# Depthwise convolution on VectorE: slices of 32 tokens times 31 taps with a sum along the taps, in place of 31 steps a block

## The chip, the cores and the metric

The kernel runs on the 8 cores of one Trainium2 chip. The cores don't talk to each other: each computes 128 of the 1024 tokens and repeats what it needs of the rest. A time is device microseconds (us) of the slowest core. A core has five engines with a queue of instructions each: TensorE (PE in the profile, its weight loads PEld), VectorE (DVE), ScalarE (ACT), GpSimd (POOL) and SyncE (SP), which here only issues the loads of weights. Within an engine the order of the instructions is fixed; between engines they wait for each other with semaphores.

## The reference

Two layers of a transformer encoder with d_model 1024. Layer 0 is attention and a SwiGLU feed-forward network, layer 1 a Conformer convolution module and a feed-forward network. The change lies in the convolution module:

```python
h = x @ w_in + b_in                       # 1024 x 2048
h = h[..., :D] * sigmoid(h[..., D:])      # GLU
h = conv_general_dilated(h, dw[:, None, :], window_strides=(1,), padding=[(15, 15)],
                         feature_group_count=D) + dw_b   # each channel alone, 31 taps
h = layer_norm(h, ln_g, ln_b)             # over the 1024 channels
h = silu(h)
return h @ w_out + b_out
```

So an output of the convolution is `out[c, t] = dw_b[c] + sum over j of dw[j, c] * h[c, t + j - 15]`, with j from 0 to 30. The layer norm after it needs all 1024 channels of a token.

## The kernel before

All matrix products are done in float32 parts: a weight chunk of 128x1024 is loaded to one of 6 buffers (`raw`), ScalarE rounds it to `w_hi` (L804), and VectorE or GpSimd takes the remainder `w_lo = raw - w_hi` (L1088, L1435; every third item belongs to GpSimd). `high(until)` and `low(until)` are these steps up to an item, put by hand between the other work of an engine. SyncE loads item n only when the remainder of item n - 6 has been taken (L362), so a remainder that comes late makes a load come late, and ScalarE, whose queue is in order, stands at the rounding of that item. Rounded chunks lie in a ring of 13 slots.

The convolution module runs in this order. The input projection has 4 groups (11 to 14 in the count of the code, `g`), each of which gives two channel blocks of 128 channels. In a group TensorE multiplies, VectorE adds the bias (`up_f`, L1385) and joins the halo rows (`up_h`, L1316, which waits for ScalarE's copy `low_h`, L972), ScalarE takes the sigmoid, VectorE multiplies (`gate`, L1390), GpSimd does the same for the 30 halo rows (L1559, L1564, L1567), TensorE transposes, and ScalarE copies the result to `glu` (L1012 to L1015): for each block 128 channels by 158 tokens, the core's own 128 and 15 on each side. In ScalarE's queue the blocks of group g - 1 are copied in group g, behind `high(...)` (L1018) and behind the copy `low_h` of group g.

The 8 channel blocks are shared out. Block 0 is GpSimd's: for each tap a multiplication into `tap` (L1547) and an addition to `conv` (L1553), 62 operations of 128x128, of which 16 stand between the groups 12 and 13 and their successors and 46 after `low(OUT_CHUNK + 6)`. Blocks 1, 2 and 3 are VectorE's: for each tap and block one operation `conv = glu * weight + conv` of 128x128 (L1364; the first tap adds the bias instead, L1359), 93 in all, in three portions: taps 0 to 2 ahead of group 14's `up_f`, taps 3 to 14 after the groups, the rest after the diagonals of the third TensorE block. Blocks 4 to 7 are TensorE's: it multiplies `glu` by diagonal matrices (L739) that VectorE (`diags` buffer 0, L1375, four operations of up to 8 taps) and ScalarE (buffer 1, L1035) build. VectorE builds those of the first block inside group 14 and those of the third after it; for the third it waits until TensorE has finished the first.

Then TensorE sums the channels, block by block in the order 1, 2, 3, 4, 5, 0, 6, 7 (L758), VectorE subtracts the mean (L1405), and normalisation, SiLU and the output projection follow one another with little beside them. Everything after the convolution therefore waits for the last of the three engines to finish its blocks.

Of the kernel before, what the change touches and what calls it, by code (L numbers as in the profile page):

```python
# [19 lines left out]
F32 = mybir.dt.float32  # L20
F32R = mybir.dt.float32r
I32 = mybir.dt.int32
ALU = mybir.AluOpType
# [3 lines left out]
P = 128  # L27
# [14 lines left out]
TAPS = 31  # L42
PAD = TAPS // 2
OWN = SEQ // CORES
# [8 lines left out]
POOL_BLOCKS = 1  # L53
DVE_BLOCKS = (1, 2, 3)
PE_BLOCKS = (4, 5, 6, 7)
POOL_EARLY, DVE_EARLY, DVE_MIDDLE = 4, 3, 15
DIAGS = 8
NT = SEQ // P
ALPHA = float(4 ** 0.25)
# [8 lines left out]
C_DW = C_GKV + NKV  # L68
C_DWB = C_DW + TAPS * NK
# [23 lines left out]
def slot_of(chunk):  # L93

    return chunk if chunk < NK else (chunk - NK) % SLOTS
# [10 lines left out]
def on_pool(item):  # L106

    if item < 2 * NK:
        return item % 2 == 1
    if item < FIRST_CHUNK:  # L110
        return True
    return item % 3 == 0
# [17 lines left out]
def trunk(nc, xT, x_tok, positions, mask, cols_in, rows_in, b_in, b_out, wd, uq, ukv, chunks, out):  # L130
    ctx = ExitStack()
    with ctx:
        def sb(name, shape, dt=F32):
            return ctx.enter_context(nc.sbuf_tensor(name, shape, dt))

        def sem(name):
            return ctx.enter_context(nc.semaphore(name))
# [4 lines left out]
        cols = sb("cols", [P, N_COLS])  # L142
# [13 lines left out]
        def region(start_kb, *specs):  # L156

            got = []
            with ExitStack() as r:
                gaps[0] += 1  # L160
                if start_kb:
                    r.enter_context(nc.sbuf_tensor(f"gap{gaps[0]}", [P, start_kb * 256], F32))
                for name, shape, dt in specs:
                    got.append(r.enter_context(nc.sbuf_tensor(name, shape, dt)))
            return got
# [34 lines left out]
        for s in range(SLOTS):  # L200
# [6 lines left out]
        bin_b, glu, conv, tap, bout_b = region(  # L207
            130, ("bin_b", [P, IN_GROUPS, 2 * WIDE], F32), ("glu", [P, NK, WIN], F32), ("conv", [P, NK, OWN], F32),
            ("tap", [P, 2, POOL_BLOCKS, OWN], F32), ("bout_b", [P, D], F32))
# [2 lines left out]
            ("up_h", [P, 2, 2 * WIDE], F32), ("low_h", [P, 2, 2 * WIDE], F32))  # L212

        [diags] = region(24 + 8 * slot_of(OUT_CHUNK + SLOTS - 4), ("diags", [P, 2, TAPS, P], F32))
        [squares] = region(188, ("squares", [P, NK, OWN], F32))

        bank = [ctx.enter_context(nc.psum_tensor(f"bank{i}", [P, HALF], F32)) for i in range(5)]
# [28 lines left out]
        y_done, sum_ps, centred, sq_done, var_ps, var_done, rstd_done, diag_done, rstd_ps, scaled = (sem(n) for n in (  # L246
            "y_done", "sum_ps", "centred", "sq_done", "var_ps", "var_done", "rstd_done", "diag_done", "rstd_ps", "scaled"))
# [4 lines left out]
        glu_done, tap_done, pool_tap, diags_dve, diags_act, block_ps, block_out, conv_done = (sem(n) for n in (  # L252
            "glu_done", "tap_done", "pool_tap", "diags_dve", "diags_act", "block_ps", "block_out", "conv_done"))
# [10 lines left out]
        def chunk_item(c):  # L264
            return FIRST_CHUNK + c
# [65 lines left out]
        IN_GROUP, FFN1_GROUP = GROUPS, GROUPS + IN_GROUPS  # L331

        def group_chunk(g):
            if g < IN_GROUP:
                return FFN0_CHUNK + 4 * g
            return IN_CHUNK + 4 * (g - IN_GROUP) if g < FFN1_GROUP else FFN1_CHUNK + 4 * (g - FFN1_GROUP)
# [731 lines left out]
        def _(v):  # L1068
            V = nc.vector
            tt, sub, stt = V.tensor_tensor, ALU.subtract, V.scalar_tensor_tensor  # L1070
            own_steps = [0]

            def link(ins):

                own_steps[0] += 1
                ins.then_inc(dve_steps, 1)
                v.wait_ge(dve_steps, own_steps[0])
# [3 lines left out]
            def low(until):  # L1081

                while split[0] < until:
                    item = split[0]
                    if not on_pool(item):
                        v.wait_ge(hi_done, item + 1)
                        for r, h, l in split_views(item):
                            ins = tt(l, r, h, sub)  # L1088
                        ins.then_inc(lo_dve, 1)
                    split[0] += 1  # L1090
# [31 lines left out]
            for h in range(2):  # L1122
                for r in (slice(0, 32), slice(64, 96)):
                    ins = tt(kr[r, halves[h]], bank[3 * h + 2][r, :], kr_low[r, halves[h]], ALU.add)
# [8 lines left out]
            for m in range(NQ):  # L1133
                ins = stt(out=cq_lo[:, m, :], in0=bank[6][:, WIN * m:WIN * (m + 1)],
                          scalar=cols[:, C_GQ + m:C_GQ + m + 1], in1=cq_hi[:, m, :], op0=ALU.mult, op1=sub)
# [22 lines left out]
            for i in range(PAIRS):  # L1158
                b, ps = i % 2, q_bank[i % len(q_bank)]
# [4 lines left out]
                for j in range(2):  # L1164
                    r = slice(NOPE * j, NOPE * (j + 1))
                    ins = tt(q_f[0:NOPE, b, j, :], ps[r, wide], q_rstd[r, :], ALU.mult)
                ins.then_inc(qn_f_done, 1)
                for j in range(2):
                    r = slice(NOPE * j, NOPE * (j + 1))
                    ins = tt(q_rot[0:NOPE, b, j, :], ps[r, WIN:2 * WIN], tab_q[r, :], ALU.mult)  # L1170
# [7 lines left out]
                for j in range(2):  # L1178
                    r = slice(ROPE * j, ROPE * (j + 1))
                    ins = tt(q_rope[NOPE:QK, b, j, :], q_rot[r, b, 0, :], q_rot[r, b, 1, :], ALU.add)  # L1180
# [11 lines left out]
            for b in range(2):  # L1192
                for j in range(2):
                    ins = tt(k_lo[NOPE:QK, b, j, :], kr[NOPE:QK, :], k_hi[NOPE:QK, b, j, :], sub)
# [153 lines left out]
            norm(1)  # L1348


            def convolve(begin, end):

                v.wait_ge(glu_done, DVE_BLOCKS[-1] // 2 + 1)
                for j in range(begin, end):
                    for n, b in enumerate(DVE_BLOCKS):
                        w = cols[:, C_DW + TAPS * b + j:C_DW + TAPS * b + j + 1]
                        src = glu[:, b, j:j + OWN]
                        if j == 0:
                            ins = V.tensor_scalar(conv[:, b, :], src, w, cols[:, C_DWB + b:C_DWB + b + 1],  # L1359
                                                  ALU.mult, ALU.add)  # L1360
                        else:

                            v.wait_ge(tap_done, len(DVE_BLOCKS) * (j - 1) + n + 1)
                            ins = stt(out=conv[:, b, :], in0=src, scalar=w, in1=conv[:, b, :],  # L1364
                                      op0=ALU.mult, op1=ALU.add)
                        ins.then_inc(y_done if j == TAPS - 1 else tap_done, 1)

            def tap_diagonals(c):

# [8 lines left out]

            for g in range(IN_GROUP, IN_GROUP + IN_GROUPS):
                low(chunk_item(group_chunk(g) + 8))  # L1380
                if g == FFN1_GROUP - 1:
                    convolve(0, DVE_EARLY)
                wait_used(v, group_chunk(g) + 3)
                v.wait_ge(bin_in, 16)
                tt(up_f[:, g % 2, :], bank[g % 2][:], bin_b[:, g - IN_GROUP, :], ALU.add).then_inc(main_read, 1)  # L1385
                whole_products(g)
                if g == FFN1_GROUP - 1:
                    tap_diagonals(0)
                v.wait_ge(gate_done, g + 1)
                tt(gate[:, g % 2, :], up_f[:, g % 2, 0:WIDE], gate[:, g % 2, :], ALU.mult).then_inc(hid_done, 1)  # L1390
            low(chunk_item(OUT_CHUNK + 6))
            convolve(DVE_EARLY, DVE_MIDDLE)
            tap_diagonals(2)
            convolve(DVE_MIDDLE, TAPS)

            v.wait_ge(bout_in, 16)
            v.wait_ge(ln_done, ln_before(3))
# [12 lines left out]
            for m in range(NK):  # L1410
                stt(out=conv[:, m, :], in0=conv[:, m, :], scalar=cols[:, C_CG + m:C_CG + m + 1], in1=bank[7][:, 0:OWN],
                    op0=ALU.mult, op1=ALU.mult).then_inc(scaled, 1)
# [247 lines left out]
```

## Time and profile before

| what | value |
|---|---|
| time, median of 3 runs | 821.69 us |
| lowest and highest | 820.65 and 822.65 us |
| profiled execution: span of the slowest core (core 7) | 823.9 us |
| spans of the 8 cores | 809.3 to 823.9 us |
| busy: PE, DVE, ACT, POOL | 79%, 63%, 45%, 39% |

For the profiled execution the profile gives the spans of the cores; that of the slowest is the device time of that execution as far as it shows one. In a timeline a row is one group of like instructions in a row of an engine's queue: when it starts, how long it takes, engine, line, operation, what it writes and reads, how many, and in brackets how long the engine had been idle before it and what released it. An instruction that has been issued but can't get at memory yet is shown as running.

### The profile page before, as it was taken

The numbers are of one execution on the slowest core, as the hardware profiler recorded it, in microseconds if no ns is written. First come the engines' busy times: TensorE is split into PE (matmuls) and PEld (weight loads), VectorE is DVE, ScalarE is ACT, GpSimd is POOL, SyncE is SP. The second block draws the span as 40 slices with busy tenths as digits, with TensorE's granted clock in tenths as the row PEclk, the third lists the DMA queues.
The fourth block names the chain that finished last, engine by engine and source line by source line (L and its number), as shares of the span: only waits on it lengthen the run. The fifth ranks groups of instructions, "written<-read, shape, count | busy, mean of one in ns | idle before, by whom it ended". The sixth has DMA issues, their size and how long they took to land.

```text
span 823.9 us, 8850 instructions; the slowest of 8 cores (809.3 to 823.9 us)
## 1 busy us (share of the span) xinstructions
PE 654.2 (79%) x3292; PEld 536.3 (65%) x3292; DVE 518.1 (63%) x665; ACT 374.5 (45%) x598; POOL 320.9 (39%) x234
## 2 busy tenths in 40 slices
PE   2798673799999998959988949968855866977595
PEld 2688572688999987647766637746645855755484
DVE  5505687446667745467676656444599976776674
ACT  4722135154545424427544455433356244656551
POOL 4322535133433333325332444304789323344351
PEclk9795555779999955869999968888978877899788
DMA  6531130000000002916655549805441015888880
GB/s 185 182 105 40 51 103 25 12 15 27 26 1 2 1 1 100 286 55 208 200 190 199 196 145 300 297 1 182 136 167 52 1 29 211 274 294 265 280 271 36
DMA packets 29844, 106.09 MB, mean 129 GB/s; under 512 B 3404, under 2 KB 3660, under 8 KB 29674
## 3 DMA queue, kind: packets, MB, share of 16 engines
q1 hardware_dynamic: 28362, 99.76, 36.8%
q0 software_dynamic: 1440, 5.77, 2.0%
q8 instruction: 26, 0.43, 0.2%
q14 instruction: 16, 0.13, 0.0%
HBM read 104.99 MB, written 0.52 MB: 128 GB/s over the span
## 4 chain that ended last, share of the span: by engine, by line
PE 39%; DVE 29%; DMA 14%; issue 7%; ACT 6%; POOL 4%; SPq 0%; POOLq 0%; ACTq 0%; DVEq 0%
DMA raw<-chunks 12%; DVE w_lo L1088 8%; DVE conv L1364 4%; PE bank L620 3%; PE bank L401 3%; PE bank L621 3%; PE bank L402 3%; PE bank L403 3%; PE bank L622 3%; PE st_ps L403 3%; PE st_ps L402 2%; PE st_ps L401 2%; POOL w_lo L1435 2%; PE bank L538 2%; DVE diags L1375 2%
## 5 line engine op out<-in xcount | busy, mean ns | idle before, releaser
L804 ACT CAST w_hi<-raw 128x1024 fp32r<-128x1024 f32 x164 | 169.2, 1051 | 147.0 <-DMA raw<-chunks 124.8
L1088 DVE TENSOR_TENSOR w_lo<-raw,w_hi 128x1024 fp32r<-128x1024 f32 x110 | 203.3, 1892 | 25.4 <-ACT w_hi L804 25.2
L1435 POOL TENSOR_TENSOR w_lo<-raw,w_hi 128x1024 fp32r<-128x1024 f32 x54 | 135.6, 2514 | 101.7 <-ACT w_hi L804 98.9
L620 PE MATMUL bank<-w_hi,act_hi 128*128 128x512 f32 x240 | 102.5, 427 | 26.2 <-DVE w_lo L1088 12.7
L621 PE MATMUL bank<-w_lo,act_hi 128*128 128x512 f32 x240 | 99.2, 413 | 0.0
L622 PE MATMUL bank<-w_hi,act_lo 128*128 128x512 f32 x240 | 97.8, 407 | 0.0
L620 PEld LDWEIGHTS bank<-w_hi,act_hi 128*128 128x128 f32 x240 | 48.2, 201 | 47.2 <-issue 22.8
L1478 POOL TENSOR_TENSOR p_lo<-p_f,p_hi 128x1264 fp32r<-128x1264 f32 x16 | 46.2, 2887 | 81.4 <-ACT p_hi L908 81.4
L622 PEld LDWEIGHTS bank<-w_hi,act_lo 128*128 128x128 f32 x240 | 48.2, 201 | 11.0
L621 PEld LDWEIGHTS bank<-w_lo,act_hi 128*128 128x128 f32 x240 | 48.5, 202 | 9.0
L1218 DVE TENSOR_REDUCE tile_max<-bank 128x1 f32<-128x512 f32 (+1 forms) x64 | 42.1, 683 | 15.7 <-PE bank L538 15.4
L625 PE MATMUL bank<-w_lo,act_h 128*64 128x512 f32 x120 | 47.7, 397 | 0.0
L624 PE MATMUL bank<-w_hi,act_h 128*64 128x512 f32 x120 | 47.6, 397 | 0.0
L739 PE MATMUL bank<-glu,diags 128*128 128x128 f32 x248 | 31.8, 295 | 18.8 <-DVE diags L1375 18.8
L739 PEld LDWEIGHTS bank<-glu,diags 128*128 128x128 f32 x248 | 31.2, 210 | 19.1 <-issue 18.8
L1335 DVE TENSOR_TENSOR gate<-bank,gate 128x256 f32<-128x256 f32 x22 | 9.3, 424 | 52.6 <-ACT gate L992 52.5
L579 PE MATMUL bank<-p_hi,v_hi 128*128 128x158 f32 x128 | 39.9, 312 | 1.7 <-DVE o_f L1234 1.7
L581 PE MATMUL bank<-p_lo,v_hi 128*128 128x158 f32 x128 | 39.7, 310 | 0.0
L1520 POOL TENSOR_TENSOR gate_h<-gate_h,up_h 30x256 f32<-30x256 f32 x11 | 9.6, 874 | 76.2 <-ACT gate_h L996 76.2
L401 PE MATMUL st_ps<-q_hi,k_hi 98*128 98x158 f32 x128 | 37.8, 295 | 1.8 <-ACT p_f L902 1.8
L538 PE MATMUL bank<-k_hi,q_hi 96*128 96x512 f32 (+1 forms) x64 | 28.3, 453 | 13.5 <-ACT k_hi L878 12.6
L402 PE MATMUL st_ps<-q_lo,k_hi 98*128 98x158 f32 x128 | 38.8, 303 | 0.0
(254 smaller groups left out, 1608.9 us busy)
## 6 DMA issues: line engine op xcount, KB each, us to landing
raw<-chunks SPq DMA_DIRECT2D x164, 512.0 KB, 5.6
raw<-xT SPq DMA_DIRECT2D x8, 512.0 KB, 5.5
gb<-rows_in POOLq DMA_DIRECT2D x8, 512.0 KB, 6.3
raw<-uq SPq DMA_DIRECT2D x8, 384.0 KB, 4.6
raw<-wd SPq DMA_DIRECT2D x8, 352.0 KB, 6.7
raw<-ukv SPq DMA_DIRECT2D x4, 512.0 KB, 3.3
bin_b<-b_in POOLq DMA_DIRECT2D x1, 1024.0 KB, 6.4
res<-x_tok SPq DMA_DIRECT2D x1, 512.0 KB, 3.5
```

What stands on the lines that cost most here:

```text
L401: mm(dst, a_hi, b_hi, start=start, stop=False)
L402: mm(dst, a_hi, b_lo, start=False, stop=False)
L403: return mm(dst, a_lo, b_hi, start=False, stop=stop)
L620: mm(main, a_hi, w_hi, start=start, stop=False)
L621: mm(main, a_hi, w_lo, start=False, stop=False)
L622: ins = mm(main, a_lo, w_hi, start=False, stop=stop)
L624: mm(halo, a_h, w_hi, start=start, stop=False)
L625: ins = mm(halo, a_h, w_lo, start=False, stop=stop)
L739: ins = mm(block_bank[c][:, 0:OWN], diags[:, c % 2, j, :], glu[:, b, j:j + OWN], start=j == 0, stop=j == TAPS - 1)
L804: ins = copy(h, r)
L1088: ins = tt(l, r, h, sub)
L1435: ins = G.tensor_tensor(l, r, h, sub)
```

## The change

VectorE's blocks are computed one after the other. A block is cut into 4 slices of 32 tokens. For a slice one operation multiplies all 31 shifted windows of `glu` (an access pattern in which both the token and the tap step by one element) by the 31 weights, repeated for each token, into a new buffer `prod` of 32x31 = 992 elements a partition; a second one sums `prod` along the taps into the 32 columns of `conv`. Each of the two waits for the one before it. After the fourth slice the bias is added to the block. Block 1 is done inside the projection, at the end of group 13; blocks 2 and 3 at the end. The diagonals of the third TensorE block now come right behind `low(OUT_CHUNK + 6)`, ahead of both.

```diff
--- before.py
+++ after.py
@@ -53,7 +53,7 @@
 POOL_BLOCKS = 1
 DVE_BLOCKS = (1, 2, 3)
 PE_BLOCKS = (4, 5, 6, 7)
-POOL_EARLY, DVE_EARLY, DVE_MIDDLE = 4, 3, 15
+POOL_EARLY = 4
 DIAGS = 8
 NT = SEQ // P
 ALPHA = float(4 ** 0.25)
@@ -212,6 +212,7 @@
             ("up_h", [P, 2, 2 * WIDE], F32), ("low_h", [P, 2, 2 * WIDE], F32))
 
         [diags] = region(24 + 8 * slot_of(OUT_CHUNK + SLOTS - 4), ("diags", [P, 2, TAPS, P], F32))
+        [prod] = region(200, ("prod", [P, OWN // 4, TAPS], F32))
         [squares] = region(188, ("squares", [P, NK, OWN], F32))
 
         bank = [ctx.enter_context(nc.psum_tensor(f"bank{i}", [P, HALF], F32)) for i in range(5)]
@@ -1348,22 +1349,20 @@
             norm(1)
 
 
-            def convolve(begin, end):
-
-                v.wait_ge(glu_done, DVE_BLOCKS[-1] // 2 + 1)
-                for j in range(begin, end):
-                    for n, b in enumerate(DVE_BLOCKS):
-                        w = cols[:, C_DW + TAPS * b + j:C_DW + TAPS * b + j + 1]
-                        src = glu[:, b, j:j + OWN]
-                        if j == 0:
-                            ins = V.tensor_scalar(conv[:, b, :], src, w, cols[:, C_DWB + b:C_DWB + b + 1],
-                                                  ALU.mult, ALU.add)
-                        else:
-
-                            v.wait_ge(tap_done, len(DVE_BLOCKS) * (j - 1) + n + 1)
-                            ins = stt(out=conv[:, b, :], in0=src, scalar=w, in1=conv[:, b, :],
-                                      op0=ALU.mult, op1=ALU.add)
-                        ins.then_inc(y_done if j == TAPS - 1 else tap_done, 1)
+            def convolve(n):
+
+                b = DVE_BLOCKS[n]
+                v.wait_ge(glu_done, b // 2 + 1)
+                for h in range(4):
+                    if n or h:
+                        v.wait_ge(tap_done, 4 * n + h)
+                    half = slice(OWN // 4 * h, OWN // 4 * (h + 1))
+                    src, w = glu[:, b, half], cols[:, C_DW + TAPS * b:C_DW + TAPS * (b + 1)]
+                    windows = bass.AP(tensor=src.tensor, offset=src.offset, ap=[list(src.ap[0]), [1, OWN // 4], [1, TAPS]])
+                    link(tt(prod[:], windows, w.unsqueeze(1).to_broadcast([P, OWN // 4, TAPS]), ALU.mult))
+                    V.tensor_reduce(conv[:, b, half], prod[:], axis=mybir.AxisListType.X, op=ALU.add).then_inc(tap_done, 1)
+                v.wait_ge(tap_done, 4 * n + 4)
+                V.tensor_scalar_add(conv[:, b, :], conv[:, b, :], cols[:, C_DWB + b:C_DWB + b + 1]).then_inc(y_done, 1)
 
             def tap_diagonals(c):
 
@@ -1378,8 +1377,6 @@
 
             for g in range(IN_GROUP, IN_GROUP + IN_GROUPS):
                 low(chunk_item(group_chunk(g) + 8))
-                if g == FFN1_GROUP - 1:
-                    convolve(0, DVE_EARLY)
                 wait_used(v, group_chunk(g) + 3)
                 v.wait_ge(bin_in, 16)
                 tt(up_f[:, g % 2, :], bank[g % 2][:], bin_b[:, g - IN_GROUP, :], ALU.add).then_inc(main_read, 1)
@@ -1388,10 +1385,12 @@
                     tap_diagonals(0)
                 v.wait_ge(gate_done, g + 1)
                 tt(gate[:, g % 2, :], up_f[:, g % 2, 0:WIDE], gate[:, g % 2, :], ALU.mult).then_inc(hid_done, 1)
+                if g == FFN1_GROUP - 2:
+                    convolve(0)
             low(chunk_item(OUT_CHUNK + 6))
-            convolve(DVE_EARLY, DVE_MIDDLE)
             tap_diagonals(2)
-            convolve(DVE_MIDDLE, TAPS)
+            convolve(1)
+            convolve(2)
 
             v.wait_ge(bout_in, 16)
             v.wait_ge(ln_done, ln_before(3))
```

VectorE's queue around the groups 13 and 14 before. `up_f`, `up_h` and `gate` are the steps of a group, `w_lo` the remainders of weight chunks.

```order
L1390 TENSOR_TENSOR gate<-up_f,gate 128x256
L1088 TENSOR_TENSOR w_lo<-raw,w_hi 128x1024 x3
L1359 TENSOR_SCALAR conv<-glu,cols 128x128 x3
L1364 SCALAR_TENSOR_TENSOR conv<-glu,cols,conv 128x128 x6
L1385 TENSOR_TENSOR up_f<-bank,bin_b 128x512
L1316 TENSOR_TENSOR up_h<-bank,low_h 30x512
L1375 TENSOR_TENSOR diags<-ident,cols 128x1024 x3
```

The same place now (lines after the edit are one higher down to the function that changes, a few lower behind it); of the four slices of block 1 the last two stand here.

```order
L1362 TENSOR_TENSOR prod<-glu,cols 128x992
L1363 TENSOR_REDUCE conv<-prod 128x32
L1362 TENSOR_TENSOR prod<-glu,cols 128x992
L1363 TENSOR_REDUCE conv<-prod 128x32
L1365 TENSOR_SCALAR conv<-conv,cols 128x128
L1089 TENSOR_TENSOR w_lo<-raw,w_hi 128x1024 x3
L1382 TENSOR_TENSOR up_f<-bank,bin_b 128x512
L1317 TENSOR_TENSOR up_h<-bank,low_h 30x512
L1374 TENSOR_TENSOR diags<-ident,cols 128x1024 x3
```

Nine operations stood between the three remainders and `up_f`; now nine larger ones stand ahead of the remainders.

VectorE's queue behind group 14 before, up to the residual.

```order
L1088 TENSOR_TENSOR w_lo<-raw,w_hi 128x1024
L1364 SCALAR_TENSOR_TENSOR conv<-glu,cols,conv 128x128 x36
L1375 TENSOR_TENSOR diags<-ident,cols 128x1024 x3
L1375 TENSOR_TENSOR diags<-ident,cols 128x896
L1364 SCALAR_TENSOR_TENSOR conv<-glu,cols,conv 128x128 x48
L1398 SCALAR_TENSOR_TENSOR res<-res,bout_b 128x1024
```

The same place now, down to the first slice of block 2; seven more slices, two biases and the residual follow.

```order
L1089 TENSOR_TENSOR w_lo<-raw,w_hi 128x1024
L1374 TENSOR_TENSOR diags<-ident,cols 128x1024 x3
L1374 TENSOR_TENSOR diags<-ident,cols 128x896
L1362 TENSOR_TENSOR prod<-glu,cols 128x992
L1363 TENSOR_REDUCE conv<-prod 128x32
```

The diagonals move ahead of all that is left of the convolution, and the remainder ahead of them stays where it was.

## Rows read from the trace of the kernel before

**Rows 1.** The page: the span, and the chain that ended last, by engine.
```profile
span 823.9 us, 8850 instructions; the slowest of 8 cores (809.3 to 823.9 us)
PE 39%; DVE 29%; DMA 14%; issue 7%; ACT 6%; POOL 4%; SPq 0%; POOLq 0%; ACTq 0%; DVEq 0%
```

**Rows 2.** Timeline of VectorE, 601 to 659 us; the columns are as told above.
```profile
601.07 4.45 DVE L1088 TENSOR_TENSOR w_lo<-raw,w_hi 128x1024 fp32r<-128x1024 f32 x3
605.44 1.30 DVE L1359 TENSOR_SCALAR conv<-glu,cols 128x128 f32<-128x128 f32 x3
...
609.25 0.68 DVE L1385 TENSOR_TENSOR up_f<-bank,bin_b 128x512 f32<-128x512 f32 x1
609.86 0.67 DVE L1316 TENSOR_TENSOR up_h<-bank,low_h 30x512 f32<-30x512 f32 x1
610.45 9.78 DVE L1375 TENSOR_TENSOR diags<-ident,cols 128x1024 f32<-128x1024 f32 x4
...
620.69 1.47 DVE L1088 TENSOR_TENSOR w_lo<-raw,w_hi 128x1024 fp32r<-128x1024 f32 x1
622.09 16.94 DVE L1364 SCALAR_TENSOR_TENSOR conv<-glu,cols,conv 128x128 f32<-128x128 f32 x36
638.95 5.41 DVE L1375 TENSOR_TENSOR diags<-ident,cols 128x1024 f32<-128x1024 f32 x4
644.29 13.50 DVE L1364 SCALAR_TENSOR_TENSOR conv<-glu,cols,conv 128x128 f32<-128x128 f32 x48
657.72 1.21 DVE L1398 SCALAR_TENSOR_TENSOR res<-res,bout_b 128x1024 f32<-128x1024 f32 x1
```

**Rows 3.** Timeline of TensorE: the last two TensorE blocks, then the channel sums.
```profile
640.52 15.64 PE L739 MATMUL bank<-glu,diags 128*128 128x128 f32 x124 [11.02 <-DVE diags L1375]
657.32 2.13 PE L758 MATMUL st_ps<-conv,ones 128*128 128x128 f32 x16 [1.17 <-DVE conv L1364]
```

**Rows 4.** Timeline of GpSimd, 588 to 646 us.
```profile
588.53 0.40 POOL L1547 TENSOR_TENSOR tap<-glu,cols 128x128 f32<-128x128 f32 x1
589.01 0.46 POOL L1553 TENSOR_TENSOR conv<-tap,conv 128x128 f32<-128x128 f32 x1
589.43 0.40 POOL L1547 TENSOR_TENSOR tap<-glu,cols 128x128 f32<-128x128 f32 x1
...
601.39 1.49 POOL L1564 TENSOR_TENSOR gate_h<-gate_h,up_h 30x256 f32<-30x256 f32 x1 [0.53 <-ACT gate_h L1026]
602.96 1.48 POOL L1567 TENSOR_TENSOR gate_h<-gate_h,mask_col 30x256 f32<-30x256 f32 x1
604.40 1.37 POOL L1547 TENSOR_TENSOR tap<-glu,cols 128x128 f32<-128x128 f32 x1
...
609.14 2.39 POOL L1435 TENSOR_TENSOR w_lo<-raw,w_hi 128x1024 fp32r<-128x1024 f32 x1
...
619.25 1.24 POOL L1547 TENSOR_TENSOR tap<-glu,cols 128x128 f32<-128x128 f32 x1
...
640.64 1.38 POOL L1547 TENSOR_TENSOR tap<-glu,cols 128x128 f32<-128x128 f32 x1
...
645.63 0.45 POOL L1553 TENSOR_TENSOR conv<-tap,conv 128x128 f32<-128x128 f32 x1
```

**Rows 5.** Timeline of ScalarE in group 14, and behind it.
```profile
605.63 1.05 ACT L804 CAST w_hi<-raw 128x1024 fp32r<-128x1024 f32 x1 [1.48 <-DMA raw<-chunks]
606.70 0.58 ACT L972 COPY low_h<-bank 30x512 f32<-30x512 f32 x1
```

**Rows 6.** Timeline of SyncE's queue: the load behind the first remainder of 601.07.
```profile
602.31 0.33 SPq L371 DMA_DIRECT2D raw<-chunks  x1
```

**Rows 7.** VectorE operations that resemble the new ones: timelines, one line, and the page's group.
```profile
567.19 1.22 DVE L1088 TENSOR_TENSOR w_lo<-raw,w_hi 128x1024 fp32r<-128x1024 f32 x1
14.06 1.80 DVE L1100 SCALAR_TENSOR_TENSOR ang<-turns,ang 128x256 f32<-128x256 f32 x4
L1218 DVE TENSOR_REDUCE tile_max<-bank x64: 669/680/693, 144.9 to 293.0; 128x1 f32<-128x512 f32 x32, 30x1 f32<-30x512 f32 x32
L1088 DVE TENSOR_TENSOR w_lo<-raw,w_hi 128x1024 fp32r<-128x1024 f32 x110 | 203.3, 1892 | 25.4 <-ACT w_hi L804 25.2
```

## The prediction

> **What bounds the kernel now.** I read the page first: no engine fills the span, and of the chain that ended last TensorE has 39% and VectorE 29% [rows 1], so a gain or loss has to be found in a stage. Then the timelines of all engines from 590 to 670 us. From 601.07 to 658.9 VectorE is never idle [rows 2]. TensorE ends its last blocks at 656.16 and starts the channel sums at 657.32, released by VectorE's last convolution step; the sums end at 659.45 [rows 3]. GpSimd has finished block 0 at 646.08 [rows 4]. So here VectorE sets the end, TensorE has 1.2 us to spare and GpSimd 11.2 us. What follows is one dependent chain, so I carry a shift of the end of the sums one to one to the end of the kernel.
>
> **What the old form costs.** From the starts of the neighbouring rows: 605.44 to 609.25, 622.09 to 638.95 and 644.29 to 657.72, that is 3.8 + 16.9 + 13.4 = 34.1 us for 93 steps [rows 2]. In the second portion a step takes 16.9 / 36 = 0.47 us, while GpSimd works; in the third, mostly alone, 0.28. At 0.28 all 93 would be 26 us: 8 us of the 34 are contention with GpSimd.
>
> **What the new form costs.** No row shows the multiplication over windows or a sum from SBUF with 32 results. Nearest rows: a subtraction of 1024 elements with two inputs takes 1.22 when alone; a reduction of 512 takes 0.68, which leaves 1.05 ns an element; four chained operations of 256 take 1.80, 0.45 each, so 0.18 fixed [rows 7]. A chained operation of 992 elements: 0.18 + 1.04 = 1.22. Both are chained, so a slice is 2.45 us; a block 4 x 2.45 + 0.35 for the bias (three like it take 1.30 [rows 2]) = 10.2, three blocks 30.5, alone. Bounds for each of the two: below 0.68 (as if the length did not count), above 1.89, the mean of the two-input operation of 1024 in all its contention [rows 7]. For twelve slices these are 12 x 2 x 0.54 = 13 us less and 12 x 2 x 0.67 = 16 us more on VectorE. I take 1.22, since both operations are one element after another as in those rows. So on VectorE alone the edit removes 34.1 and adds 30.5.
>
> The Trainium skill ("VectorE: DVE Perf Modes", Rules for kernel authors) tells one to minimise the number of operations, and calls a reduction the slowest operation, to be restructured. The count falls from 93 to 27, but the elements that pass double, and by the rows the second half of the rule weighs more: alone, 26 us become 30.5. I follow the rows.
>
> **GpSimd pays.** While VectorE multiplies from two SBUF inputs, GpSimd's operation waits: a tap step that takes 0.40 alone, at 588.53 [rows 4], takes 1.37 at 604.40 and 1.38 at 640.64, each next to such an operation of VectorE [rows 2, 4]. From 638.95 to 644.29 VectorE's four diagonals take 1.34 each instead of 1.14 and GpSimd finishes four steps. So of a row of such operations each lets one GpSimd step through and pays 0.2 to 0.25 for it. Short steps alternate: GpSimd's 46 late steps took 619.25 to 646.08, 26.8 us, 21 if alone (two take 0.90, 588.53 to 589.43 [rows 4]).
>
> The Trainium skill ("SBUF — State Buffer", SBUF: two separate sides) describes this as an exclusive lock on a shared pair of ports, held for a whole instruction by whichever starts first. The rows agree: 1.37 against 0.40. The page gives the lock to a VectorE operation with two SBUF inputs, which the reduction is not; by it the reductions leave GpSimd free.
>
> **The walk through the new order**, on this trace's clock.
> 1. Block 1 starts at 601.07, where the remainders stood. Four slices 9.8, and two waits of 0.25 for GpSimd: 610.9. GpSimd meanwhile does two halo steps and 8 tap steps, slowed by the multiplications, and comes to its remainder (609.14 before, 2.39 long [rows 4]) near 610.0; it holds VectorE's bias or first remainder until 612.4. Bias 0.25, remainder 1.1: done at 613.7, before 602.3.
> 2. Behind this remainder hangs a load. SyncE issued it at 602.31 [rows 6], ScalarE's rounding started at 605.63 after an idle wait for it, and only then came `low_h`, until 607.28 [rows 5]. Load 3.3, rounding 1.05, copy 0.6: 613.7 + 5.0 = 618.7. VectorE has done the other remainders and `up_f` by 616.6, so it idles 2.1 us in front of `up_h`, with everything in its queue behind that: this stall is new. `up_h` 0.6: the diagonals start at 619.3, 8.9 later than 610.45 [rows 2].
> 3. The first diagonals took 9.7 to the next start, 1.1 of it waiting for GpSimd's remainder, which is now over: 8.8, to 628.1. `gate` 0.5 and the remainder 1.4: 630.0, 7.9 later than 622.09. The second diagonals 5.3 [rows 2]: 635.4. Their new wait, for TensorE's first block, costs nothing: that needs about 1 us after the first diagonals. `gate` and the remainder give it 1.9; were that cover gone, the eight slices behind it in VectorE's queue would start up to 1 us later.
> 4. Eight slices and two biases, 19.6 + 0.7: VectorE ends at 655.7, 2.0 before the 657.7 of now.
> 5. TensorE: block 4 by 629, 5 by 637, 6 and 7 in 15.6 more [rows 3]: about 654. Not last.
> 6. GpSimd's 46 late steps start at 627.1 (group 14's halo waits for `up_h` and is late like it). Until 635.4 it meets six two-input operations in a row and does about 8. In a slice, one step is held by the multiplication and ends 0.3 after it; in the remaining 0.95 two more go: 3 steps per 2.45 us. Eight slices 24, two beside the biases; 12 are left at 655.7. Two pass beside the residual (1.2), then ten at 0.45: 661.4. If instead a fourth step wins each time against the multiplication, a slice is 2.7 with 4 steps: VectorE ends at 657.7, 4 steps are left, GpSimd ends at 660.0.
> 7. TensorE's order puts block 0 sixth: after GpSimd 6 of 16 sum matmuls remain, 0.8 of the 2.13 [rows 3]. Sums end at 660.8 to 662.2 against 659.45: 1.4 to 2.8 later.
>
> I take 2.2. GpSimd has become the last engine. On the profiled execution (823.9, itself 2.2 above the median of the runs) that is 826.1; on the median 821.7 + 2.2 = **823.9 us**.
>
> **Rivals.**
> - A, faster: GpSimd keeps its old pace because the windowed and repeated operands don't shut it out. 627.1 + 26.8 = 653.9, before VectorE's 655.7; sums at 657.5: 2.0 faster, 819.7; if the idle 2.1 of step 2 also stays away, 817.6. For it: the old short steps alternate nearly without harm to GpSimd. Against it: the diagonals have a repeated operand too and shut GpSimd out [rows 2, 4]. It decides from the point where GpSimd ends before 657.
> - B, much slower: the reduction shuts GpSimd out as well. Then 2 steps in 2.95 us: VectorE ends at 635.4 + 8 x 2.95 + 0.9 = 659.9, 18 steps done, 20 left, 10 us more: sums near 670, 10 us slower, 832. For it: nothing but that VectorE's only reduction rows read PSUM [rows 7].
> - C, no change: terms of the walk each 0.5 to 1 too dear (GpSimd gets one or two steps more ahead of 635.4, the load lands sooner than in 3.3): 0.5 to 1.5 slower, 822.2 to 823.2.
> - D: the reduction pays per result of 31 elements, say by the upper bound 1.89 instead of 1.22: block 1 ends 2.7 later, eight slices 5.4 later, VectorE ends at 663.8 and GpSimd fits in beside it: about 828.
>
> **How the numbers follow.** Forecast 0.45, A 0.17, B 0.09, C 0.20, D 0.09. What a measurement of this kernel can tell from no change is 0.2%, 1.6 us. Faster is A and a little of the others, 0.18; within 0.2% is C and the lower part of the forecast, 0.29; slower is the rest, 0.53. The range leaves out B and half of A: 820.2 to 829. The forecast's own range is 822.8 to 825.
>
> **What would show it.** Right: `conv` of GpSimd (tap steps) ending after VectorE's last bias add, near 660; the channel sums released by GpSimd in the middle; tap steps of 1.3 beside each multiplication and of 0.45 beside each reduction; ScalarE's rounding in group 14 idle until about 617, and an idle 2 us of VectorE before `up_h`; slices of 2.45 to 2.7 us. Wrong: steps of GpSimd under 0.6 throughout (A), over 1.2 throughout (B), a reduction far from 1.2 us (D), or `up_h` without idle time ahead of it.

## The result, and the profile after

The changed kernel takes 829.72 us (median of 4 runs, 828.63 to 831.39) against 822.17 of the kernel before in the same comparison: ratio 1.0097, 95% interval 1.0076 to 1.0118, 7 to 8 us slower. The direction was forecast, 2.2 us of it; the time lies just outside the range, which ended at 829. (Medians below are of all runs of a kernel, and some include executions in which one half of the chip was disturbed; the ratios leave those out.)

The loss lies in one stretch. From the start of the third group's `gate` on VectorE (599.71 before) to the first matmul of the output projection (669.51 before) it was 70.2 us, median of the 8 cores, and it is now 77.6: 7.4 of the 7.5 us. I call it the stage; times in it are given as "gate + x", since cores and executions reach it at different times. What an edit costs ahead of that `gate` it does not show, and in four of the runs below that matters.

The page of the changed kernel: the chain has given VectorE's share to GpSimd, which stood at 4% [rows 1].

```profile
span 826.8 us, 8784 instructions; the slowest of 8 cores (816.5 to 826.8 us)
PE 39%; DVE 24%; DMA 14%; POOL 9%; issue 7%; ACT 6%; SPq 0%; POOLq 0%; ACTq 0%; DVEq 0%
```

The timeline of VectorE on its slowest core, abridged (gate at 597.21, so 2.5 earlier than in the rows of before [rows 2]).

```profile
598.57 1.18 DVE L1362 TENSOR_TENSOR prod<-glu,cols 128x992 f32<-128x992 f32 x1
599.79 1.19 DVE L1363 TENSOR_REDUCE conv<-prod 128x32 f32<-128x992 f32 x1
...
611.05 3.49 DVE L1089 TENSOR_TENSOR w_lo<-raw,w_hi 128x1024 fp32r<-128x1024 f32 x3
614.46 0.68 DVE L1382 TENSOR_TENSOR up_f<-bank,bin_b 128x512 f32<-128x512 f32 x1
617.35 0.68 DVE L1317 TENSOR_TENSOR up_h<-bank,low_h 30x512 f32<-30x512 f32 x1 [2.22 <-ACT low_h L973]
617.96 4.47 DVE L1374 TENSOR_TENSOR diags<-ident,cols 128x1024 f32<-128x1024 f32 x4
622.37 0.41 DVE L1387 TENSOR_TENSOR gate<-up_f,gate 128x256 f32<-128x256 f32 x1
622.70 1.21 DVE L1089 TENSOR_TENSOR w_lo<-raw,w_hi 128x1024 fp32r<-128x1024 f32 x1
627.98 6.32 DVE L1374 TENSOR_TENSOR diags<-ident,cols 128x1024 f32<-128x1024 f32 x4 [4.08 <-PE bank L740]
634.22 1.44 DVE L1362 TENSOR_TENSOR prod<-glu,cols 128x992 f32<-128x992 f32 x1
635.70 1.19 DVE L1363 TENSOR_REDUCE conv<-prod 128x32 f32<-128x992 f32 x1
636.92 1.48 DVE L1362 TENSOR_TENSOR prod<-glu,cols 128x992 f32<-128x992 f32 x1
...
656.03 0.38 DVE L1365 TENSOR_SCALAR conv<-conv,cols 128x128 f32<-128x128 f32 x1
```

The two operations of a slice take 1.18 and 1.19 us where nothing is in the way, and a slice beside GpSimd 2.70. The 2.22 idle ahead of `up_h` is there. But the first four diagonals took 4.47, their undisturbed time, and not the 8.8 of the forecast, and the second four began with an idle time of 4.08, waiting for TensorE. GpSimd's timeline says why.

```profile
618.11 6.92 POOL L1558 TENSOR_TENSOR up_h<-up_h,bin_b 30x512 f32<-30x512 f32 x1 [9.57 <-DVE up_h L1317]
...
629.25 1.37 POOL L1546 TENSOR_TENSOR tap<-glu,cols 128x128 f32<-128x128 f32 x1
...
634.58 1.34 POOL L1546 TENSOR_TENSOR tap<-glu,cols 128x128 f32<-128x128 f32 x1
636.00 0.46 POOL L1552 TENSOR_TENSOR conv<-tap,conv 128x128 f32<-128x128 f32 x1
636.41 0.40 POOL L1546 TENSOR_TENSOR tap<-glu,cols 128x128 f32<-128x128 f32 x1
636.89 0.46 POOL L1552 TENSOR_TENSOR conv<-tap,conv 128x128 f32<-128x128 f32 x1
637.30 1.35 POOL L1546 TENSOR_TENSOR tap<-glu,cols 128x128 f32<-128x128 f32 x1
...
660.95 0.45 POOL L1552 TENSOR_TENSOR conv<-tap,conv 128x128 f32<-128x128 f32 x1
```

Group 14's halo step, which runs 1.25 to 1.3 us otherwise, shows 6.92: issued 0.15 after the first diagonal started, it got through only when the four diagonals, `gate` and the remainder had all passed, at 623.9, and ran its own 1.1. All eight cores show 6.92 or 6.93. The lines from 634.58 are the rhythm of a slice: one step held beside the multiplication (1.34), three at full speed beside the reduction.

TensorE's timeline, then three windows of it with the granted clock in the column after the five engines.

```profile
656.46 1.65 PE L759 MATMUL st_ps<-conv,ones 128*128 128x128 f32 x6 [5.72 <-DVE conv L1365]
661.46 1.65 PE L759 MATMUL st_ps<-conv,ones 128*128 128x128 f32 x6 [3.34 <-POOL conv L1552]
664.55 3.58 PE L429 MATMUL st_ps<-ones,squares 128*128 128x1 f32 x16 [1.44 <-ACT squares L1056]
...
636.20:650.30 14.10, 14.10 (x126) 14.10 (x127) 13.75 (x12) 10.68 (x35) 13.24 (x22) 1.00 0.01 1
661.40:663.20 1.80, 1.65 (x6) 1.36 (x6) 0.06 (x1) 0.00 (x0) 0.00 (x1) 0.50 0.00 0
664.50:668.20 3.70, 3.58 (x16) 3.49 (x16) 0.04 (x1) 1.88 (x2) 0.00 (x0) 0.50 0.00 0
```

GpSimd releases the last six sums. They take 1.65, where 16 took 2.13 before [rows 3], and the sums of squares 3.58, where they took 1.95: TensorE, idle 5.7 and 3.3 us ahead of them, has fallen from its 2.4 GHz level (1.00) to the 1.2 GHz one (0.50). Before, on the core of the rows, it went from its last block into the sums after 1.2 us and kept 1.00 through both; on four of the eight cores the squares took 2.40 to 2.55 even then.

### The profile page after: what moved, and what is told of

It reads as the page before. It is cut to its first block, busy times and chain, and to the rows that moved or that the text cites. A ratio compares the mean times of both kernels' runs of the same rounds, so it can differ in the third digit from the quotient of the medians.

```text
span 826.8 us, 8784 instructions; the slowest of 8 cores (816.5 to 826.8 us)
## 1 busy us (share of the span) xinstructions
PE 654.4 (79%) x3292; PEld 536.4 (65%) x3292; DVE 509.5 (62%) x599; ACT 374.5 (45%) x598; POOL 331.8 (40%) x234
## 4 chain that ended last, share of the span: by engine, by line
PE 39%; DVE 24%; DMA 14%; POOL 9%; issue 7%; ACT 6%; SPq 0%; POOLq 0%; ACTq 0%; DVEq 0%
DMA raw<-chunks 12%; DVE w_lo L1089 8%; PE bank L402 3%; PE bank L621 3%; PE bank L404 3%; PE bank L403 3%; PE bank L622 3%; PE bank L623 3%; POOL w_lo L1434 3%; PE st_ps L404 2%; PE st_ps L403 2%; PE st_ps L402 2%; POOL conv L1552 2%; PE bank L539 2%; POOL tap L1546 2%
## 5 line engine op out<-in xcount | busy, mean ns | idle before, releaser
L1089 DVE TENSOR_TENSOR w_lo<-raw,w_hi 128x1024 fp32r<-128x1024 f32 x110 | 199.7, 1858 | 21.9 <-ACT w_hi L805 21.8
L1434 POOL TENSOR_TENSOR w_lo<-raw,w_hi 128x1024 fp32r<-128x1024 f32 x54 | 138.2, 2562 | 94.5 <-ACT w_hi L805 92.5
L621 PEld LDWEIGHTS bank<-w_hi,act_hi 128*128 128x128 f32 x240 | 48.4, 202 | 49.0 <-issue 27.4
L740 PE MATMUL bank<-glu,diags 128*128 128x128 f32 x248 | 29.9, 285 | 17.1 <-DVE diags L1374 16.4
L740 PEld LDWEIGHTS bank<-glu,diags 128*128 128x128 f32 x248 | 29.5, 200 | 17.2 <-issue 16.5
L1203 DVE TENSOR_TENSOR k_lo<-bank,k_hi 64x512 fp32r<-64x512 f32 x32 | 20.6, 683 | 29.9 <-ACT k_hi L879 29.7
```

The source lines that it names most:

```text
L621: mm(main, a_hi, w_hi, start=start, stop=False)
L740: ins = mm(block_bank[c][:, 0:OWN], diags[:, c % 2, j, :], glu[:, b, j:j + OWN], start=j == 0, stop=j == TAPS - 1)
L1434: ins = G.tensor_tensor(l, r, h, sub)
```

## The experiments

Theory 1: the order costs the time (block 1 ahead of the remainders, and what follows from it). Theory 2: the form costs it (the multiplications hold GpSimd back). Under each run the stage is the median of its 8 cores in the profiled execution; the stage settles what the times are too close to tell.

### The form alone, in the old places

```diff
+                if g == FFN1_GROUP - 1:
+                    convolve(0, 1)
...
-                if g == FFN1_GROUP - 2:
-                    convolve(0)
             low(chunk_item(OUT_CHUNK + 6))
+            convolve(1, 7)
             tap_diagonals(2)
-            convolve(1)
-            convolve(2)
+            convolve(7, 12)
```

> The new form of a slice (multiply, then reduce) at the places of the old steps: one slice ahead of group 14's bias step, six slices after the groups, then the diagonals of the third TensorE block, then five slices. Theory 1 (the loss comes from the order: block 1 ahead of the remainders, and what follows from it at group 14's halo step on GpSimd): VectorE's eleven late slices take 2.7 each, GpSimd does four tap steps in each and is not last; the end of the channel sums lies within 1 us of before, so 821 to 823.5 us against 822.2 of before. Theory 2 (the loss comes from the form: the multiplications hold GpSimd back, wherever they stand): GpSimd again ends last, 827 to 830 us.

Measured: 825.6 us, ratio 1.0022 (0.9991 to 1.0054), stage 71.9, 1.7 more than before. VectorE ends its blocks at gate + 53.5, 4.5 earlier than before (58.0). GpSimd ends at gate + 58.5, 12.1 later than its 46.4, and releases the last sums; they end at gate + 60.2 against 59.7. The other 1.2 of the 1.7 are TensorE's low clock in the squares. In the time theory 1 is nearer: the sums end within 0.5 us of before, and the 5 to 8 us of theory 2 did not come. In the mechanism it missed, since GpSimd is last here too. The timeline of GpSimd shows the long hold again, this time on a tap step, behind the four diagonals, `gate`, the remainder and the first multiplication of a slice:

```profile
608.27 0.45 POOL L1554 TENSOR_TENSOR conv<-tap,conv 128x128 f32<-128x128 f32 x1
608.68 7.61 POOL L1548 TENSOR_TENSOR tap<-glu,cols 128x128 f32<-128x128 f32 x1
616.37 0.46 POOL L1554 TENSOR_TENSOR conv<-tap,conv 128x128 f32<-128x128 f32 x1
```

### The order alone, in the old form

```diff
-                if g == FFN1_GROUP - 1:
-                    convolve(0, DVE_EARLY)
...
+                if g == FFN1_GROUP - 2:
+                    convolve(0, 10)
...
-            convolve(DVE_EARLY, DVE_MIDDLE)
             tap_diagonals(2)
-            convolve(DVE_MIDDLE, TAPS)
+            convolve(10, TAPS)
```

> The old form (one step a tap and block) in the new order: taps 0 to 9 of the three VectorE blocks at the end of group 13, the diagonals of the third TensorE block right after the groups, the other 21 taps behind. Theory 1 (order): ScalarE's rounding in group 14 waits for its load as in the changed kernel, VectorE idles ahead of up_h, GpSimd's halo step of group 14 is held for about 7 us by the four diagonals, and the kernel is 4 to 10 us slower than before, 826 to 832. Theory 2 (form): no such loss, within 2 us of before.

Measured: 829.97 us, ratio 1.0071 (1.0033 to 1.011), stage 76.1, 5.9 more than before. GpSimd's halo step takes 6.92 here too, and VectorE's idle time ahead of `up_h` is there (2.58). But it is not GpSimd that ends last: it ends at gate + 57.2, and VectorE at 62.7. TensorE, idle 8.25 us ahead of the sums, takes 3.78 for all 16 of them, and on most cores it is back to 1.95 or so in the squares. So most of the loss appears with the order alone, without the new form. That order 5.9 and form 1.7 add up to nearly the 7.4 of both together is no proof that the parts are independent, since another engine ends last.

### Block 1 in idle time, ahead of the bias step of group 13

```diff
                 low(chunk_item(group_chunk(g) + 8))
+                if g == FFN1_GROUP - 2:
+                    convolve(0)
                 wait_used(v, group_chunk(g) + 3)
...
-                if g == FFN1_GROUP - 2:
-                    convolve(0)
```

> The changed kernel, but block 1 is computed in group 13 between its remainders and its bias step, where VectorE idled 3.9 + 7.8 us before. Theory 1 (order): the remainders of group 14 and the load behind them are as early as before, the diagonals start near the place of before less 2.5 us, GpSimd's tap steps too, and all blocks are ready some 6 to 8 us earlier than before; minus up to 2.5 us for TensorE's lower clock in the sums: 814 to 818 us. Theory 2 (form): GpSimd still pays for the same eight multiplications late, so it is still last and the gain over the changed kernel is small, 824 to 828.

Measured: 824.86 us, ratio 0.9998 (0.9968 to 1.0028), stage 68.5: 9.1 less than the changed kernel, 1.7 less than before. But block 1 now stands ahead of the stage, and it is not free there. VectorE's row of before, then two of this run:

```profile
590.29 0.69 DVE L1385 TENSOR_TENSOR up_f<-bank,bin_b 128x512 f32<-128x512 f32 x1 [3.91 <-PE bank L625]
```

```profile
595.46 0.68 DVE L1384 TENSOR_TENSOR up_f<-bank,bin_b 128x512 f32<-128x512 f32 x1
597.22 0.68 DVE L1317 TENSOR_TENSOR up_h<-bank,low_h 30x512 f32<-30x512 f32 x1 [1.08 <-ACT low_h L973]
```

`up_f` comes 16.7 us after the `gate` of the group before instead of 8.2, and from that `gate` to the one at which the stage starts it is 19.4 us (median of the cores) against 16.6 before and 16.7 in the changed kernel: 2.8 of the idle time were not to be had. Over both stretches this place is worth 6.4 us against the changed kernel and is 1.1 slower than before; the two ratios, 1.0097 and 0.9998, put it at 8 us, with 3 us of uncertainty. The time lies in the range of theory 2, and the expected 6 to 8 us under before did not come. Inside the stage the diagonals began where they should, and a tap step of GpSimd was held beside them, with its 3 steps, its remainder and group 14's halo step behind it:

```profile
605.54 0.40 POOL L1546 TENSOR_TENSOR tap<-glu,cols 128x128 f32<-128x128 f32 x1
606.01 6.63 POOL L1552 TENSOR_TENSOR conv<-tap,conv 128x128 f32<-128x128 f32 x1
...
652.81 0.45 POOL L1552 TENSOR_TENSOR conv<-tap,conv 128x128 f32<-128x128 f32 x1
```

VectorE ends its blocks at gate + 49.2, GpSimd at gate + 55.1, and the clock is lost again (sums 1.65, squares 3.58).

### VectorE waits for the halo step ahead of the diagonals

```diff
                 if g == FFN1_GROUP - 1:
+                    v.wait_ge(biased, g - IN_GROUP + 1)
                     tap_diagonals(0)
```

> The changed kernel, but VectorE waits for GpSimd's halo bias of group 14 before it begins the four diagonals of the first TensorE block. Theory 1: that step of GpSimd took 6.9 us because the four diagonals and two operations behind them kept it out; with the wait it takes 1.2, VectorE's diagonals start 1.3 later, GpSimd's late tap steps start about 5 us earlier, and the kernel gains 3 to 5 us over the changed one: 825 to 827. Rival (the held step does not matter, since TensorE's first block and the load set the pace): 829 to 831, the 1.3 us of the wait lost.

Measured: 830.34 us, ratio 1.0052 (1.0016 to 1.0089), stage 76.0: 1.6 less than the changed kernel, not 3 to 5; the time lies in the range of the rival, and by the times alone a gain of 1.6 us could not be told from none. The step takes 1.25 and the late taps start at gate + 27.5 on the slowest core instead of 32.0, but the diagonals now alternate with GpSimd (7.96), and GpSimd's 46 late steps take 35.1 us instead of 32.2: it ends at gate + 62.6 instead of 64.2. The lost 4.5 us at the start of the taps is worth 1.6 at their end.

```profile
613.52 1.25 POOL L1559 TENSOR_TENSOR up_h<-up_h,bin_b 30x512 f32<-30x512 f32 x1 [9.26 <-DVE up_h L1317]
...
620.44 1.37 POOL L1547 TENSOR_TENSOR tap<-glu,cols 128x128 f32<-128x128 f32 x1
```

### What keeps GpSimd out: gaps between the diagonals, or a wait ahead of them

```diff
-                for js in diag_taps:
+                for i, js in enumerate(diag_taps):
+                    if c == 0 and i:
+                        v.wait_ge(diags_dve, i)
```

> The changed kernel, but each of the four diagonal operations of the first TensorE block waits for the one before it, so there is a gap of some 0.05 us between them. Theory 1a (GpSimd is kept out because VectorE's two-input operations follow each other without a gap): GpSimd's halo step of group 14 gets in behind the first of them and takes 1.5 to 2.5 us instead of 6.9; its late tap steps start about 5 us earlier; from the third gate to the output projection about 76 us like wait_halo, against 77.6 of the changed kernel and 70.2 of before. Theory 1b (a gap between them changes nothing, GpSimd waits for a real pause of VectorE): 6.9 us and 77.6 as in the changed kernel.

```diff
                 if g == FFN1_GROUP - 1:
+                    v.wait_ge(up_read, g + 1)
                     tap_diagonals(0)
```

> The changed kernel, but VectorE waits for its own up_h before the first of the four diagonal operations; those follow each other without a gap as before. Theory 1a (only gaps between the diagonals matter): the halo step of group 14 still takes 6.9 us, 77.6 us from the third gate to the output projection. Theory 1c (what matters is how the first diagonal starts: directly behind an unhindered operation it and its followers keep GpSimd out, behind a wait they do not): the halo step takes about 1.5 to 2.5 us and the stretch is 76.

Measured: chained diagonals 829.88 us, ratio 1.0061 (1.0032 to 1.009), stage 75.8; the single wait for VectorE's own `up_h` 830.38 us, 1.0088 (1.0058 to 1.0119), stage 76.1. Neither time differs from the changed kernel's beyond its interval; the traces and the stage tell. The timelines of GpSimd with chained diagonals, then of VectorE with the single wait, and GpSimd's halo steps there:

```profile
616.13 2.18 POOL L1560 TENSOR_TENSOR up_h<-up_h,bin_b 30x512 f32<-30x512 f32 x1 [9.52 <-DVE up_h L1317]
```

```profile
619.28 0.68 DVE L1317 TENSOR_TENSOR up_h<-bank,low_h 30x512 f32<-30x512 f32 x1 [2.19 <-ACT low_h L973]
619.99 8.82 DVE L1374 TENSOR_TENSOR diags<-ident,cols 128x1024 f32<-128x1024 f32 x4
...
L1559 POOL TENSOR_TENSOR up_h<-up_h,bin_b x4: 1280/1284/2299, 572.4 to 620.0; 30x512 f32<-30x512 f32 x4
```

Either edit frees the step: 2.18 and 2.30 instead of 6.92, and the diagonals take 8.82 instead of 4.47. In the second, the diagonals still follow each other directly; only the first starts behind a wait, 0.1 us later than it would. So in these runs the sequence keeps GpSimd out when its first operation starts directly behind an unhindered one. That fits the kernel before, where the same four came directly behind `up_h` but the first was held by GpSimd's remainder, and alternated [rows 2, 4]. Why the start decides for all that follow is not settled by these runs.

### TensorE kept busy

```diff
+                for _ in range({2: 18, 5: 10}.get(m, 0)):
+                    mm(bank[5][:, 0:P], ones[:], ident[:], start=True, stop=True)
                 if b < POOL_BLOCKS:
                     pe.wait_ge(conv_done, 1)
```

> The changed kernel, with 18 extra products of ones and the identity into an unused bank ahead of TensorE's wait for the third VectorE block and 10 ahead of its wait for GpSimd's block; nothing reads them. Theory (TensorE's clock): the last three blocks' sums take 0.8 us instead of 1.65 and the sums of squares 2.0 instead of 3.58, because TensorE's granted clock is 1.0 there and not 0.5, and the stretch from the third gate to the output projection falls from 77.6 to 75.2. Rival (these matmuls are slow for another reason, such as waiting for operands): both durations stay, 77.6.

Measured: 831.51 us, ratio 1.0071 (1.0039 to 1.0102), stage 76.95, 0.7 less than the changed kernel and not the 2.4 expected. Windows of TensorE over the last six sums and the squares:

```profile
661.30:662.40 1.10, 0.94 (x6) 0.74 (x6) 0.10 (x1) 0.00 (x0) 0.00 (x0) 1.00 0.00 0
663.70:667.30 3.60, 3.57 (x16) 3.49 (x16) 0.00 (x0) 1.83 (x2) 0.00 (x0) 0.50 0.00 0
```

The sums are back at 1.00 and 0.94 us; the squares are not. TensorE had idle times left, 1.7 and 1.8 ahead of the two groups of sums and 1.4 ahead of the squares; that they are the reason is shown only by the run further down that fills them. The share of the sums in the clock's price is shown here, that of the squares there.

### The first remainder ahead of block 1

```diff
                 if g == FFN1_GROUP - 2:
+                    low(chunk_item(OUT_CHUNK) + 1)
                     convolve(0)
```

> The changed kernel, but the first of group 14's three weight remainders on VectorE, the one behind which ScalarE's load hangs, is taken ahead of block 1; the other two stay behind it. Theory: VectorE's idle 2.2 us ahead of up_h goes and ScalarE's wait of 14 us for the load falls to about 2, so the diagonals start some 1 us earlier (2.2 of idle less the remainder's 1.1, which only moves); the other 9 us that block 1 takes ahead of the bias step stay, and from the third gate to the output projection it is 75.5 to 77 us against 77.6. Rival (the late load is the main cost of the place): the stretch falls to 70 to 72.

Measured: 827.01 us, ratio 1.005 (1.003 to 1.0071), stage 75.3 on every core, 2.3 less. ScalarE's wait for the load falls from 14.02 to 1.76, the idle time of VectorE is gone, and the diagonals start 2.3 us earlier, not the 1 that I expected. So step 2 of the prediction is right in mechanism and in size. That most of the rest is block 1's 12 us in the path of group 14 is what is left over, and no run shows it by itself.

```profile
603.02 1.05 ACT L805 CAST w_hi<-raw 128x1024 fp32r<-128x1024 f32 x1 [1.76 <-DMA raw<-chunks]
604.09 0.58 ACT L973 COPY low_h<-bank 30x512 f32<-30x512 f32 x1
```

### The cures together, and towards a faster version

idle_chain_busy is the kernel of the idle place with chained diagonals and 12 and 10 extra products.

> Block 1 in group 13's idle time as in idle_place, the first diagonals chained, and extra products (12 and 10) in TensorE's two waits of the channel sums. If each cause of the loss is what I take it for, GpSimd's tap steps end about 4 us earlier than in idle_place (whose step of 6.6 us beside the diagonals goes), the sums lose no clock, and the stretch from the third gate to the output projection is 62 to 65 us against 68.5 of idle_place and 70.2 of before: 5 to 8 us faster than before, 814 to 818. If the chained diagonals do nothing: 66 us, 3 to 5 us faster.

Measured: 820.53 us, ratio 0.9971 (0.9952 to 0.999), stage 65.1. The gain over before is 1 to 4 us, not 5 to 8. The long hold is gone (group 14's halo step takes 1.4 to 2.3), the squares take 1.95 on five of the eight cores; GpSimd still ends last, at gate + 53.8, VectorE at 48.8. In part_taps VectorE takes over the last four taps of GpSimd's block (POOL_TAPS is 27), and only 3 extra products stand ahead of TensorE's wait for it.

```diff
             tap_diagonals(2)
...
+            link(tt(some, windows, cols[:, C_DW + POOL_TAPS:C_DW + TAPS].unsqueeze(1).to_broadcast([P, OWN, late]), ALU.mult))
+            ins = V.tensor_reduce(part[:, 0, :], some, axis=mybir.AxisListType.X, op=ALU.add)
+            link(ins)
...
             convolve(1)
             convolve(2)
...
-            convolve(2 * POOL_EARLY, TAPS)
+            convolve(2 * POOL_EARLY, POOL_TAPS)
...
+            G.tensor_tensor(conv[:, first, :], conv[:, first, :], part[:], ALU.add).then_inc(conv_done, 1)
```

> idle_chain_busy, and the last four taps of GpSimd's block are computed by VectorE (one multiplication of 512 elements and one reduction, 1.5 us) between the second diagonals and block 2; GpSimd adds them in one step, so it has 7 steps fewer; 3 instead of 10 extra products ahead of TensorE's wait for it. If GpSimd's count of steps is what ends the stage there, it ends 2.5 to 3 us earlier, close to VectorE's end, and the stretch from the third gate to the output projection is 62 to 63.5 us against 65.1: about 2 us faster than idle_chain_busy. If VectorE or TensorE's clock takes over: 64.5 to 66.

Measured: 820.65 us, ratio 0.9979 (0.9958 to 1.0001), stage 65.1. GpSimd's tap steps end at gate + 49.5, 4.3 earlier, VectorE at 50.4, and nothing is won: TensorE idled 4.2 us and had the low clock behind it (squares 3.58 on four cores, 2.4 to 2.5 on the others). part_fill has 28 and 2 extra products instead of 12 and 3.

> part_taps with 28 instead of 12 extra products ahead of TensorE's wait for the third VectorE block, so that its gap of 4.2 us is filled, and 2 instead of 3 ahead of its wait for GpSimd. If TensorE's granted clock is what part_taps lost again (sums 1.65 and 1.49, squares 3.58), the sums take 0.94 each and the squares 1.95, and the stretch from the third gate to the output projection is 62 to 63.5 us against 65.1: 816 to 819 beside 822 to 823 of before. If the clock is not the cause: 65 us again.

Measured: 816.78 us against 821.56, ratio 0.9957 (0.9935 to 0.998), stage 62.1. TensorE's timeline:

```profile
649.49 0.94 PE L763 MATMUL st_ps<-conv,ones 128*128 128x128 f32 x6 [0.79 <-DVE conv L1369]
650.26 0.61 PE L756 MATMUL st_ps<-ident,ones 128*128 128x128 f32 x4
650.71 0.83 PE L763 MATMUL st_ps<-conv,ones 128*128 128x128 f32 x6
652.98 1.95 PE L431 MATMUL st_ps<-ones,squares 128*128 128x1 f32 x16 [1.44 <-ACT squares L1060]
```

Nothing but the number of extra products differs between the two, and 3.0 us of the stage come and go with it. This version beats both kernels. Its stage is 8.1 us shorter than before; the ratio is worth 2 to 5 us and the medians 4.8. The difference is given back ahead of the stage: like idle_place, this version and the two before it take 2.8 to 2.9 us longer from the `gate` of group 12 to that of group 13 (19.4 or 19.5 against 16.6), which leaves 5.3 here and 2.2 in idle_chain_busy.

## Why the prediction was right or wrong

- Right: the direction, and the outline of the loss. The form is no gain in the kernel (in form_only VectorE ends 4.5 us earlier than before and GpSimd 12.1 later), a slice costs what was worked out (1.18 and 1.19 for the 1.22 assumed, 2.70 beside GpSimd, four steps in it, the second of the two cases in step 6), the reduction leaves GpSimd free (steps of 0.40 and 0.46 beside it), which rules out rival B; D is out with 1.19, A with the steps of 1.35. Step 2, the load behind the first remainder, came as told: idle 2.2 for 2.1, and its removal gave 2.3.
- Wrong: step 3. It had the first diagonals alternate with GpSimd as before, 8.8 us, with the halo step of group 14 getting in behind the first. They ran through in 4.47 and kept it out for 6.92. I had carried over the alternation from a place where GpSimd happened to hold the first diagonal. So step 6 had the start of the late taps wrong, gate + 32.0 instead of 27.4; part of that is step 1, which made the way to the first remainder about 1 us too short (11.6 for 12.5). And "their new wait, for TensorE's first block, costs nothing" failed with it: with diagonals that come in 4.5 us, TensorE needs until 627.98, and VectorE idled 4.08. Step 4 fell with it: VectorE does not end 2.0 us earlier than before but 1.1 later, at gate + 59.2 instead of the forecast 56.0. The three runs that undo the hold put its price at the end of the stage at 1.5 to 1.8 us.
- Mis-sized: GpSimd in step 6. Even with the late taps on time (wait_halo) it ends at gate + 62.6, and step 6 had 60.3 to 61.7, 1 to 2 us less. It needs 35.1 us for its 46 steps there, where step 6 had 32.9 to 34.3; it starts them among the first diagonals and meets more two-input operations than the six that I counted. In the changed kernel, where they start late, they take 32.2.
- Mis-sized: step 7, 0.8 for six sums, measured 1.65; and the assumption of the first part, that all behind the sums shifts one to one: from the end of the sums to the projection it was 10.5 us and is 11.7. Both are TensorE's clock, 0.9 + 1.2 = 2.1 us; part_taps and part_fill differ by 3.0 in the same place. The prediction had TensorE done early ("not last") and never priced its idle time.
- The sum: 2.2 forecast, 1.6 hold, 1 to 2 GpSimd, 2.1 clock make 6.9 to 7.9 against 7.4 in the stage. The terms come from different runs, so this shows that they suffice, not that each is exact. The forecast said that GpSimd ends last with six sums behind it, and that came true; its start was missed by step 3 and what TensorE does afterwards by step 7.

## What to carry to other kernels

Price the work that a change puts ahead of small steps on which other queues hang, and not only the work it saves: with a remainder, a load and a halo step behind it, moving 10 us of convolution ahead of them was the larger part of the loss, and moving it into idle time of the same engine got back 9.1 us in the stage but cost 2.8 us ahead of it. Measure from a point that lies ahead of all that was moved. When an engine's finish moves, look at which engine then waits and what it does meanwhile: TensorE's idle time here cost 2 to 3 us after it was over. Contention read at one place holds for that order of arrival only.

## What the runs showed of the hardware

- A sequence of VectorE operations with two SBUF inputs can keep a GpSimd operation out for all its length: 6.92 us behind six of them, 7.61 behind seven in form_only. A wait ahead of the first, or gaps between them, brought one GpSimd operation in behind each. The Trainium skill ("SBUF — State Buffer", SBUF: two separate sides) has the pair of ports held for the whole of one instruction. By that the step would have got in after the first diagonal, 1.2 us, as it did with the wait (2.30 with its own 1.1); the run without the wait shows the hold outlasting five changes of instruction, and the measurement decides.
- The granted clock fell from 1.00 to 0.50 on a TensorE that had idled 5.7 us after 14 us of full work, was 0.50 in the sums of 1.65 behind the idle 3.3 and in the squares of 3.58, and where 28 and 2 extra products filled the waits the clock was 1.00 and the same work took 0.94, 0.83 and 1.95. The Trainium skill ("TensorE: Matmul & The Clock Gate", Part 1) tells of these two levels and of idle time as what brings the lower one; the trace agrees, 3.58 against 1.95 for the same 16 matmuls.
